# An encoder layer's feed-forward stage, with the normed rows of token blocks two to eight turned by DMA transposes instead of by TensorE

## The chip, the cores and the metric

The kernel runs on the 8 cores of one Trainium2 chip. Every core computes one of the 8 sequences of the batch, with the same program and without any exchange between the cores. The metric is the device time in microseconds (us) of the slowest core. The engines are called here as the profile calls them: PE is TensorE (PEld its weight loads), DVE is VectorE, ACT is ScalarE, POOL is GpSimd, and SPq is the queue from which SyncE issues DMAs.

## The reference, cut to what matters

One encoder layer on 4096 tokens of width 1024 per sequence. The first half (combined projection, attention, mLSTM) is untouched. The change lies in the second half:

```python
mix = jnp.concatenate([y_attn, y_mem], axis=-1) @ w_out[l]
x = x + g1[:, None, :] * mix
h = modulate(rms_norm(x, norm_ffn_g[l]), sh2, sc2)      # h * (1 + scale) + shift
ffn = (jax.nn.silu(h @ w_gate[l]) * (h @ w_up[l])) @ w_down[l]
x = x + g2[:, None, :] * ffn
return rms_norm(x, final_norm_g)
```

The hidden width is 2816, which is 22 groups of 128 columns (`NJ = 22`).

## The kernel before, in words

The instruction streams of the five engines are written out by hand, each in its own order, and meet only through semaphores. The feed-forward stage (`pe_stage5`, `act_stage5`, `dve_stage5`, `pool_stage5`, `sp_stage5`) takes about the last 1000 us of the span. It goes through 8 token blocks of 512 tokens, each 4 tiles of 128 tokens.

A block has two parts. In the **gate and up part**, PE computes for each of the 22 column groups the gate columns (L1549) and the up columns (L1555), 8 matmuls of 512 tokens each. The moving operand is `h2T`, the normed and modulated rows with the features on the partitions, [128, 8, 512] in bf16. It lies in the memory of `KT`, so the profile calls it s_KT. ACT takes the Silu of the gate columns (L1601), DVE multiplies with the up columns into `hid` (L1669). SP loads the two weight tiles of each group, 256 KB each, four groups ahead, into the rings `wgt` and `wut` (L1429, L1432).

In the **down part**, PE goes through the block's 4 token tiles: for each, two halves of 22 matmuls (`down`, L1522), and between them the output projection of the next block's tiles (`out_proj`, L1501). Beside it the next block's rows are made ready, one tile after another: DVE adds the residual (L1616, L1619), ACT takes the sum of squares (L1581), POOL makes the root (L1455, L1457), and DVE scales the row into `xn` (`norm1`, L1626). The four tiles `xn[0..3]`, [128 tokens, 1024] in bf16, lie in the memory of `Vaug`, so the profile calls them s_Vaug.

`xn` has the tokens on the partitions and `h2T` needs the features there, so the rows must be turned. Before the change PE does it in `turn` (L1511): 32 transposes of 128x128 into PSUM banks 0 to 3, placed between the two `down` halves of the fourth tile. ACT (L1588) and DVE (L1633) then each take four of the eight feature groups out of PSUM in `turned`, multiplying by `scale2` and adding `sh2` on the way, and write `h2T`. PE starts the next block's gate columns when both have finished (`ev5_act`, `ev5_dve`). The first block's rows are turned by PE in both kernels (L1535).

The order of SP's queue around the change is: the last weight tiles of a block, the mix rows of the next block (L1440), four residual loads (L1420), of which the third and fourth wait for DVE's residual of the next block's first and second tile, and then the first four pairs of weight tiles of the next block.

Of the kernel before, what the change touches and what calls it, by code (L numbers as in the profile page):

```python
# [18 lines left out]
NJ = 22  # L19
# [4 lines left out]
def build():  # L24
# [39 lines left out]
    with ExitStack() as es:  # L64
# [67 lines left out]
        with ExitStack() as pm:  # L132
# [502 lines left out]
            with ExitStack() as p2:  # L635
# [741 lines left out]
                Vflat = Vaug[:].rearrange("p c g d -> p (c g d)")  # L1377
                xn = [Vflat[:, i * 1024:(i + 1) * 1024] for i in range(4)]
                wd_in = sem("wd_in")
                wg_in, wu_in, ot_out = sems("wg_in", 4), sems("wu_in", 4), sems("ot_out", 2)  # L1380
                pe_g, pe_u, act_sg, dve_hid = sem("pe_g"), sem("pe_u"), sem("act_sg"), sem("dve_hid")
                pe_o, dve_r1, act_sq5, pool_n5, dve_xn5, pe_xT5 = (sem(n) for n in ("pe_o", "dve_r1", "act_sq5", "pool_n5", "dve_xn5", "pe_xT5"))
# [51 lines left out]
                def sp_stage5():  # L1434
                    def load_mix(tb):
                        sp.wait_ge(pe_o, 8 * tb)
                        k0 = 4 if tb < NH else 0
                        if tb == NH:
                            sp.wait_ge(yst_out, 16 * (32 - 4 * NH))
                        sp.dma_start(out=mb[:, k0:8, :], in_=mixv[:, k0:8, tb * 512:(tb + 1) * 512]).then_inc(mb_in, 16)  # L1440

                    for tb in range(NB):
                        for n in range(max(4, NJ * tb), NJ * (tb + 1)):
                            load_w(n)
                            if n == 8:
                                store_y(31)
                        if tb + 1 < NB:
                            load_mix(tb + 1)
                            for ti in range(4):
                                load_x5(4 * tb + 4 + ti)  # L1450
# [33 lines left out]
                def pe_stage5():  # L1484
                    def out_proj(tt):
                        tb, ti = tt // 4, tt % 4
                        if ti == 0:
                            pe.wait_ge(mb_in, 16 * (tb + 1))
                        for hf_ in range(2):
                            if tt >= 4:  # L1490
                                bank = 7 - hf_
                                pe.wait_ge(dve_r1, 3 * (tt - 1) + hf_ + 1)
                            else:
                                bank = (7, 5)[hf_] if tt == 2 else (4, 6)[hf_]
                                if tt >= 2:
                                    pe.wait_ge(dve_r1, 3 * (tt - 2) + hf_ + 1)
                                else:
                                    pe.wait_ge(dve_osb, 63 + hf_)
                            k0 = 4 if tb < NH else 0
                            for k in range(k0, 8):  # L1500
                                mm = pe.matmul(ps[bank][:, :], mb[:, k, ti * 128:(ti + 1) * 128], wo[:, k, hf_ * 512:(hf_ + 1) * 512],  # L1501
                                               start=(k == k0), stop=(k == 7))
                            mm.then_inc(pe_o, 1)

                    def turn(b):
                        pe.wait_ge(dve_xn5, 4 * b + 4)
                        for u in range(4):
                            for kk in range(2):
                                for i in range(4):
                                    k = 2 * u + kk  # L1510
                                    tr = pe.transpose(psb[u][:, kk * 512 + i * 128:kk * 512 + (i + 1) * 128], xn[i][:, k * 128:(k + 1) * 128], ident[:])  # L1511
                            tr.then_inc(pe_xT5, 1)

                    def down(tt, hf_):
                        tb, ti = tt // 4, tt % 4
                        if tt:
                            pe.wait_ge(dve_x2, 3 * (tt - 1) + hf_ + 1)
                        if ti == 0 and hf_ == 0:
                            pe.wait_ge(dve_osb, 64)
                            pe.wait_ge(dve_hid, NJ * (tb + 1))  # L1520
                        for j in range(NJ):
                            mm = pe.matmul(ps[4 + hf_][:, :], hid[:, j, ti * 128:(ti + 1) * 128], wdT[:, j, hf_ * 512:(hf_ + 1) * 512],  # L1522
                                           start=(j == 0), stop=(j == NJ - 1))
                        mm.then_inc(pe_d, 1)

                    out_proj(1)
                    turn_o(31, psb[0])
                    for tt in range(2, 4):
                        out_proj(tt)

                    pe.wait_ge(dve_yst, 32)
                    for i in range(4):
                        pe.wait_ge(dve_xn5, i + 1)
                        for k in range(8):
                            tr = pe.transpose(psb[k // 2][:, k % 2 * 512 + i * 128:k % 2 * 512 + (i + 1) * 128], xn[i][:, k * 128:(k + 1) * 128], ident[:])  # L1535
                            if i == 3 and k % 2 == 1:
                                tr.then_inc(pe_xT5, 1)
                    for tb in range(NB):
                        pe.wait_ge(ev5_act, 4 * (tb + 1))
                        pe.wait_ge(ev5_dve, 4 * (tb + 1))  # L1540
                        for j in range(NJ):
                            n = NJ * tb + j
                            bg = ps[2 * (j % 2)]
                            bu = ps[2 * (j % 2) + 1]
                            pe.wait_ge(wg_in[n % 4], 16 * (n // 4 + 1))
                            if j >= 2:
                                pe.wait_ge(act_sg, n - 1)
                            for k in range(8):
                                mm = pe.matmul(bg[:, :], wgt[n % 4][:, k * 128:(k + 1) * 128], h2T[:, k, :], start=(k == 0), stop=(k == 7))  # L1549
                            mm.then_inc(pe_g, 1)  # L1550
                            pe.wait_ge(wu_in[n % 4], 16 * (n // 4 + 1))
                            if j >= 2:
                                pe.wait_ge(dve_hid, n - 1)
                            for k in range(8):
                                mm = pe.matmul(bu[:, :], wut[n % 4][:, k * 128:(k + 1) * 128], h2T[:, k, :], start=(k == 0), stop=(k == 7))  # L1555
                            mm.then_inc(pe_u, 1)
                        if tb == 0:
                            pe.wait_ge(wd_in, 176)
                        more = tb + 1 < NB
                        for ti in range(4):  # L1560
                            tt = 4 * tb + ti
                            if more and ti < 3:
                                out_proj(tt + 4)
                            down(tt, 0)
                            if more and ti == 2:
                                out_proj(tt + 5)
                            if more and ti == 3:
                                turn(tb + 1)
                            down(tt, 1)

                def act_stage5():
# [9 lines left out]
                        act.activation(out=junk[:], in_=src, func=AF.Square, accum_out=(ss if kind == 5 else ss3)[:, tt:tt + 1]).then_inc(act_sq5, 1)  # L1581

                    def turned(b):
                        for u in (0, 2):
                            act.wait_ge(pe_xT5, 4 * b + u + 1)
                            for kk in range(2):
                                k = 2 * u + kk
                                act.activation(out=h2T[:, k, :], in_=psb[u][:, kk * 512:(kk + 1) * 512], func=AF.Identity,  # L1588
                                               scale=scale2[:, k:k + 1], bias=sh2[:, k:k + 1]).then_inc(ev5_act, 1)

                    for tt in range(4):
# [29 lines left out]
                def dve_stage5():  # L1621
                    def norm1(tt):
                        dve.wait_ge(pool_n5, 2 * tt + 2)
                        if tt >= 4:
                            dve.wait_ge(pe_xT5, tt // 4 * 4)
                        dve.tensor_scalar(xn[tt % 4][:], x1[:, (tt // 4) % 2, tt % 4, :], ss[:, tt:tt + 1], None, op0=ALU.mult).then_inc(dve_xn5, 1)  # L1626

                    def turned(b):
                        for u in (1, 3):
                            dve.wait_ge(pe_xT5, 4 * b + u + 1)  # L1630
                            for kk in range(2):
                                k = 2 * u + kk
                                dve.tensor_scalar(h2T[:, k, :], psb[u][:, kk * 512:(kk + 1) * 512], scale2[:, k:k + 1], sh2[:, k:k + 1],  # L1633
                                                  op0=ALU.mult, op1=ALU.add).then_inc(ev5_dve, 1)

                    def gated(tt, hf_):
# [138 lines left out]
```

## Time and profile before

| | |
|---|---|
| median of 3 runs | 2460.22 us (2458.56 to 2461.72) |
| the profiled execution's own time | 2461.01 us |
| its span (slowest core, core 2) | 2459.3 us |
| PE busy | 2244.9 us, 91% |
| ACT busy | 1357.6 us, 55% |
| DVE busy | 1100.4 us, 45% |
| POOL busy | 572.1 us, 23% |
| SP's DMA queue | 29.9% of 16 engines |

The span is the time from the first to the last instruction of the slowest core. The profiled execution takes 1.7 us more than its span. The page's slices show PE at nine tenths or more throughout the feed-forward stage. Times in a timeline are microseconds from the start of the span; a name in square brackets at a row's end tells how long the engine was idle before it and what ended that.

### The profile page before, as it was taken

The page shows a single profiled execution, that of the slowest core. Times are in us where ns is not written, and L with a number is a line of the kernel's source. Part 1 is how long each engine was busy: PE and PEld are TensorE (multiplying, and loading weights), DVE is VectorE, ACT ScalarE, POOL GpSimd, SP SyncE. Part 2 cuts the span into 40 slices and gives each one's busy share as a digit, 9 for nine tenths or more (in the row PEclk, how much of TensorE's full clock was granted, in tenths as well). Part 3 has the DMA queues.
Part 4 walks back from the last instruction along what each step waited for, and adds up shares of the span by engine and source line. Part 5 has one row for each costly group of instructions (what it writes and reads, how often), then busy time and mean ns, then how long its engine had stood idle before and what let it go on. Part 6 is the DMA issues. An engine that isn't in the chain of part 4 may idle for free.

```text
span 2459.3 us, 55047 instructions; the slowest of 8 cores (2443.4 to 2459.3 us)
## 1 busy us (share of the span) xinstructions
PE 2244.9 (91%) x19329; PEld 1180.1 (48%) x19478; DVE 1100.4 (45%) x2096; ACT 1357.6 (55%) x1739; POOL 572.1 (23%) x872
## 2 busy tenths in 40 slices
PE   2999999888899999999898879999999999999997
PEld 1444444444555565555555434444444444444443
DVE  2656665211256666666555432424242425252522
ACT  1455544799999999999999941212121212121210
POOL 2323332111334454444333300101010101010100
PEclk9999999999999999999999989999999999999998
DMA  9723331533545544434221374343434343435241
GB/s 168 166 84 91 102 88 43 128 67 87 102 114 115 121 109 111 105 86 124 66 80 61 98 159 139 117 140 125 141 125 142 121 145 120 146 120 155 103 138 43
DMA packets 135130, 276.46 MB, mean 112 GB/s; under 512 B 16592, under 2 KB 45520, under 8 KB 132944
## 3 DMA queue, kind: packets, MB, share of 16 engines
q1 hardware_dynamic: 114464, 218.26, 29.9%
q0 software_dynamic: 20400, 54.67, 11.9%
q8 instruction: 165, 2.70, 0.5%
q14 instruction: 101, 0.83, 0.1%
HBM read 253.56 MB, written 68.71 MB: 131 GB/s over the span
## 4 chain that ended last, share of the span: by engine, by line
PE 55%; ACT 28%; issue 6%; DMA 5%; DVE 3%; SPq 2%; POOL 1%; ACTq 1%; DVEq 0%; another core or an unknown queue 0%; POOLq 0%
ACT s_PT L1170 26%; PE psall L1549 12%; PE psall L1555 12%; PE psall L1522 8%; PE psall L356 6%; PE psall L993 3%; PE psall L374 2%; PE psall L1012 2%; DMA out<-s_x2b 2%; PE psall L383 2%; PE psall L363 2%; DMA s_x<-xa_s 2%; PE psall L1501 1%; PE psall L388 1%; DMA s_convb<-convbT 1%
## 5 line engine op out<-in xcount | busy, mean ns | idle before, releaser
L1170 ACT ACTIVATE s_PT<-psall 128x1024 bf16<-128x1024 f32 x1024 | 944.6, 1101 | 11.3 <-PE psall L993 9.3
L993 PE MATMUL psall<-s_q_t,s_KT 64*128 64x512 bf16 x2048 | 402.2, 385 | 93.6 <-ACT s_PT L1170 85.9
L1601 ACT ACTIVATE s_sg<-psall 128x512 f32<-128x512 f32 x176 | 104.9, 596 | 465.2 <-PE psall L1549 465.2
L1012 PE MATMUL psall<-s_Vaug,s_PT 128*128 128x65 bf16 x8192 | 342.8, 195 | 3.4 <-issue 2.7
L1012 PEld LDWEIGHTS psall<-s_Vaug,s_PT 128*128 128x128 bf16 x8192 | 280.3, 98 | 121.0 <-issue 120.2
L1549 PE MATMUL psall<-s_KT,s_wgt 128*128 128x512 bf16 x1379 | 331.3, 380 | 5.8 <-ACT s_KT L1588 2.6
L1555 PE MATMUL psall<-s_KT,s_wut 128*128 128x512 bf16 x1381 | 330.0, 379 | 1.4
L1669 DVE TENSOR_TENSOR s_hid<-s_sg,psall 128x512 bf16<-128x512 f32 x176 | 120.8, 687 | 452.4 <-PE psall L1555 445.6
L1522 PE MATMUL psall<-s_wdT,s_hid 128*128 128x512 bf16 x1375 | 307.4, 379 | 5.0 <-DVE s_x2b L1643 2.3
L1549 PEld LDWEIGHTS psall<-s_KT,s_wgt 128*128 128x128 bf16 x1408 | 137.6, 98 | 172.5 <-issue 8.8
L1522 PEld LDWEIGHTS psall<-s_wdT,s_hid 128*128 128x128 bf16 x1408 | 136.9, 98 | 169.3 <-issue 6.1
L1555 PEld LDWEIGHTS psall<-s_KT,s_wut 128*128 128x128 bf16 x1408 | 137.9, 98 | 166.5 <-issue 0.8
L993 PEld LDWEIGHTS psall<-s_q_t,s_KT 64*128 64x128 bf16 x2048 | 111.0, 92 | 217.7 <-issue 177.6
L356 PE MATMUL psall<-s_hT,s_win 128*128 128x512 bf16 x753 | 170.0, 379 | 6.5 <-ACT s_so_st L522 4.5
L1455 POOL TENSOR_SCALAR s_ss<-s_ss 128x1 f32<-128x1 f32 x32 | 15.0, 470 | 629.1 <-ACT s_junk L1581 628.8
L929 POOL TENSOR_SCALAR s_Cf<-s_Pf,s_EG 128x129 bf16<-128x129 f32 x124 | 60.7, 490 | 298.4 <-DVE s_Pf L1237 278.5
L356 PEld LDWEIGHTS psall<-s_hT,s_win 128*128 128x128 bf16 x768 | 74.3, 98 | 94.2 <-issue 9.4
L1254 DVE COPY s_Hraw<-psall 128x258 f32<-128x258 f32 x128 | 54.5, 426 | 136.2 <-PE psall L1062 135.7
L1581 ACT ACTIVATE s_junk<-s_x 128x1024 bf16<-128x1024 f32 x32 | 33.8, 1057 | 116.3 <-DVE s_x L1619 116.3
L1461 POOL TENSOR_SCALAR s_ss<-s_ss 128x1 f32<-128x1 f32 x32 | 18.4, 574 | 311.0 <-ACT s_junk L1581 311.0
L1581 ACT ACTIVATE s_junk<-s_x2b 128x1024 bf16<-128x1024 f32 x16 | 16.9, 1057 | 123.4 <-DVE s_x2b L1647 123.4
L935 POOL TENSOR_SCALAR s_Cb<-s_Pb,s_EG 128x129 bf16<-128x129 f32 x124 | 48.5, 391 | 145.9 <-DVE s_Pb L1247 120.8
(182 smaller groups left out, 2725.1 us busy)
## 6 DMA issues: line engine op xcount, KB each, us to landing
s_wgt<-wg_s SPq DMA_DIRECT2D x176, 256.0 KB, 2.7
s_wut<-wu_s SPq DMA_DIRECT2D x176, 256.0 KB, 2.7
s_xt<-x SPq DMA_DIRECT2D x36, 512.0 KB, 7.7
s_xt<-xa_s SPq DMA_DIRECT2D x26, 512.0 KB, 4.8
s_xt<-w_ada POOLq DMA_DIRECT2D x32, 256.0 KB, 5.3
s_QK<-qk_s SPq DMA_DIRECT2D x32, 256.0 KB, 4.6
out<-s_Osb POOLq DMA_DIRECT2D x16, 512.0 KB, 3.4
out<-s_x2b POOLq DMA_DIRECT2D x16, 512.0 KB, 4.0
```

The costliest lines, as they stand in the source:

```text
L356: mm = pe.matmul(ps[4 + n % 2][:, :], win[:, k, FMC + f * 128:FMC + (f + 1) * 128], hT[tb % 2][:, k, :], start=(k == 0), stop=(k == 7))
L929: pool.tensor_scalar(Cf[:, (i + 1) % 4, :], Pf[i % 2][:], EG[:, 0, i, j:j + 1], 0.0, op0=ALU.mult, op1=ALU.add).then_inc(pool_cf, 1)
L993: mm = pe.matmul(ps[2 * sl + e][:, :], KT[hp:hp + 64, kt * 128:(kt + 1) * 128], q_t[qb % 2][hp:hp + 64, pr, :], start=True, stop=True)
L1012: mm = pe.matmul(ps[4 + 2 * e][:, qs * 65:(qs + 1) * 65], PT[g % 6][:, e * 512 + qs * 128:e * 512 + (qs + 1) * 128], Vaug[:, kt, e, :], st ...
L1170: act.activation(out=PT[g % 6][:], in_=psall[:, sl * 1024:(sl + 1) * 1024], func=AF.Exp, scale=0.125).then_inc(act_exp, 1)
L1254: dve.tensor_copy(Hraw[(I // 8) % 2][:, n % 8].rearrange("p d v -> p (d v)"), FBs[I % 2][:, 0:258]).then_inc(dve_raw, 1)
L1522: mm = pe.matmul(ps[4 + hf_][:, :], hid[:, j, ti * 128:(ti + 1) * 128], wdT[:, j, hf_ * 512:(hf_ + 1) * 512], start=(j == 0), stop=(j == N ...
L1549: mm = pe.matmul(bg[:, :], wgt[n % 4][:, k * 128:(k + 1) * 128], h2T[:, k, :], start=(k == 0), stop=(k == 7))
L1555: mm = pe.matmul(bu[:, :], wut[n % 4][:, k * 128:(k + 1) * 128], h2T[:, k, :], start=(k == 0), stop=(k == 7))
L1581: act.activation(out=junk[:], in_=src, func=AF.Square, accum_out=(ss if kind == 5 else ss3)[:, tt:tt + 1]).then_inc(act_sq5, 1)
L1601: act.activation(out=sg[n % 2][:], in_=ps[2 * (j % 2)][:, :], func=AF.Silu).then_inc(act_sg, 1)
L1669: dve.tensor_tensor(out=hid[:, j, :], in0=sg[n % 2][:], in1=ps[2 * (j % 2) + 1][:, :], op=ALU.mult).then_inc(dve_hid, 1)
```

## The change

For blocks two to eight, `turn` leaves PE's stream and goes into SP's. SP waits until the up columns of the block before are done (`pe_u`), so that `h2T` is free, and then, tile by tile as `xn` becomes ready (`dve_xn5`), issues 8 DMA transposes of 128x128 from `xn[i]` straight into the place of `h2T`. They are 32 per block, 224 in all, each adding 16 to the new semaphore `xT_in`. In SP's order they stand between the first four and the fifth pair of weight tiles of the block. ACT and DVE wait for all 32 and scale and shift `h2T` in place. DVE writes the next `xn` when `xT_in` shows that the old one was read.

```diff
+                    def turn(b):
+                        sp.wait_ge(pe_u, NJ * b)
+                        for i in range(4):
+                            sp.wait_ge(dve_xn5, 4 * b + i + 1)
+                            for k in range(8):
+                                sp.dma_start(out=h2T[:, k, i * 128:(i + 1) * 128], in_=xn[i][:, k * 128:(k + 1) * 128], transpose=True).then_inc(xT_in, 16)
+
                     for tb in range(NB):
                         for n in range(max(4, NJ * tb), NJ * (tb + 1)):
+                            if tb and n == NJ * tb + 4:
+                                turn(tb)
                             load_w(n)
...
-                    def turn(b):
-                        pe.wait_ge(dve_xn5, 4 * b + 4)
-                        for u in range(4):
-                            for kk in range(2):
-                                for i in range(4):
-                                    k = 2 * u + kk
-                                    tr = pe.transpose(psb[u][:, kk * 512 + i * 128:kk * 512 + (i + 1) * 128], xn[i][:, k * 128:(k + 1) * 128], ident[:])
-                            tr.then_inc(pe_xT5, 1)
...
-                            if more and ti == 3:
-                                turn(tb + 1)
                             down(tt, 1)
...
                     def turned(b):
+                        if b:
+                            act.wait_ge(xT_in, 512 * b)
                         for u in (0, 2):
-                            act.wait_ge(pe_xT5, 4 * b + u + 1)
+                            if b == 0:
+                                act.wait_ge(pe_xT5, u + 1)
                             for kk in range(2):
                                 k = 2 * u + kk
-                                act.activation(out=h2T[:, k, :], in_=psb[u][:, kk * 512:(kk + 1) * 512], func=AF.Identity,
+                                act.activation(out=h2T[:, k, :], in_=h2T[:, k, :] if b else psb[u][:, kk * 512:(kk + 1) * 512], func=AF.Identity,
                                                scale=scale2[:, k:k + 1], bias=sh2[:, k:k + 1]).then_inc(ev5_act, 1)
...
                         dve.wait_ge(pool_n5, 2 * tt + 2)
-                        if tt >= 4:
-                            dve.wait_ge(pe_xT5, tt // 4 * 4)
+                        if 4 <= tt < 8:
+                            dve.wait_ge(pe_xT5, 4)
+                        elif tt >= 8:
+                            dve.wait_ge(xT_in, 512 * (tt // 4 - 1))
```

DVE's `turned` is changed as ACT's is.

Two places of the order. On PE, at the end of a block's down part, before:

```order
L1522 MATMUL psall<-s_wdT,s_hid 128x512 [waits dve_x2]
L1522 MATMUL psall<-s_wdT,s_hid 128x512 x21
L1511 MATMUL psall<-s_ident,s_Vaug 128x128 [waits dve_xn5]
L1511 MATMUL psall<-s_ident,s_Vaug 128x128 x31
L1522 MATMUL psall<-s_wdT,s_hid 128x512 [waits dve_x2]
L1522 MATMUL psall<-s_wdT,s_hid 128x512 x21
L1549 MATMUL psall<-s_KT,s_wgt 128x512 [waits ev5_act,ev5_dve,wg_in2]
L1549 MATMUL psall<-s_KT,s_wgt 128x512 x7
```

and the same place after the change, where the line numbers are one higher:

```order
L1523 MATMUL psall<-s_wdT,s_hid 128x512 [waits dve_x2]
L1523 MATMUL psall<-s_wdT,s_hid 128x512 x21
L1523 MATMUL psall<-s_wdT,s_hid 128x512 [waits dve_x2]
L1523 MATMUL psall<-s_wdT,s_hid 128x512 x21
L1550 MATMUL psall<-s_KT,s_wgt 128x512 [waits ev5_act,ev5_dve,wg_in2]
L1550 MATMUL psall<-s_KT,s_wgt 128x512 x7
```

The 32 transposes are gone, and with them PE's wait for `xn`; the two halves of `down` follow each other, and the gate columns still wait for ACT's and DVE's part of `h2T`. On SP, at the start of block two, before:

```order
L1429 DMA s_wgt0<-wg_s 128x1024 [waits pe_g]
L1432 DMA s_wut0<-wu_s 128x1024 [waits pe_u]
L1429 DMA s_wgt1<-wg_s 128x1024 [waits pe_g]
L1432 DMA s_wut1<-wu_s 128x1024 [waits pe_u]
L1429 DMA s_wgt2<-wg_s 128x1024 [waits pe_g]
```

and after the change:

```order
L1433 DMA s_wut1<-wu_s 128x1024 [waits pe_u]
L1448 DMA_TRANSPOSE s_KT<-s_Vaug 128x128 [waits pe_u,dve_xn5]
L1448 DMA_TRANSPOSE s_KT<-s_Vaug 128x128 x7
L1448 DMA_TRANSPOSE s_KT<-s_Vaug 128x128 [waits dve_xn5]
L1448 DMA_TRANSPOSE s_KT<-s_Vaug 128x128 x7
L1448 DMA_TRANSPOSE s_KT<-s_Vaug 128x128 [waits dve_xn5]
L1448 DMA_TRANSPOSE s_KT<-s_Vaug 128x128 x7
L1448 DMA_TRANSPOSE s_KT<-s_Vaug 128x128 [waits dve_xn5]
L1448 DMA_TRANSPOSE s_KT<-s_Vaug 128x128 x7
L1430 DMA s_wgt2<-wg_s 128x1024 [waits pe_g]
```

The 32 transposes stand between the fourth and the fifth pair of weight tiles, eight behind each wait for a tile of `xn`. ACT at the same place, after the change:

```order
L1580 ACTIVATE s_junk,s_ss<-s_Osb 128x1024 [waits dve_x2,act_sq5]
L1590 ACTIVATE s_KT<-s_KT,s_modT,s_scale 128x512 [waits xT_in]
L1590 ACTIVATE s_KT<-s_KT,s_modT,s_scale 128x512 x3
L1580 ACTIVATE s_junk,s_ss<-s_x2b 128x1024 [waits dve_x2,act_sq5]
L1603 ACTIVATE s_sg<-psall 128x512 [waits pe_g,dve_hid] x22
```

Where ACT's first and third activation waited for PE's transposes one PSUM bank at a time, the first one now waits for all 32 DMA transposes.

## Rows read from the trace of the kernel before

**Rows 1.** PE's waits, 1500 to 2459: total us, times, longest

```profile
PE psall L1549 <- DVE s_KT L1633: 1.5, 3, 0.8
```

**Rows 2.** Timeline, second block end: start, us, engine, line, operation

```profile
1675.00 0.75 DVE L1626 TENSOR_SCALAR s_Vaug<-s_x,s_ss 128x1024 bf16<-128x1024 f32 x1 [1.28 <-POOL s_ss L1457]
...
1687.80 0.76 DVE L1626 TENSOR_SCALAR s_Vaug<-s_x,s_ss 128x1024 bf16<-128x1024 f32 x1 [0.93 <-POOL s_ss L1457]
...
1694.79 0.75 DVE L1626 TENSOR_SCALAR s_Vaug<-s_x,s_ss 128x1024 bf16<-128x1024 f32 x1 [0.92 <-POOL s_ss L1457]
...
1696.33 1.95 PE L1511 MATMUL psall<-s_ident,s_Vaug 128*128 128x128 bf16 x32
1697.04 2.78 ACT L1588 ACTIVATE s_KT<-psall,s_modT,s_scale 128x512 bf16<-128x512 bf16 x4 [1.87 <-PE psall L1511]
...
1698.12 4.91 PE L1522 MATMUL psall<-s_wdT,s_hid 128*128 128x512 bf16 x21
1700.55 0.69 DVE L1643 TENSOR_TENSOR s_x2b<-psall,s_g2b 128x512 f32<-128x512 f32 x1 [5.01 <-DMA out<-s_x2b]
1701.16 1.89 DVE L1633 TENSOR_SCALAR s_KT<-psall,s_scale,s_modT 128x512 bf16<-128x512 bf16 x4
...
1703.31 1.89 PE L1549 MATMUL psall<-s_KT,s_wgt 128*128 128x512 bf16 x8 [0.28 <-DVE s_KT L1633]
```

**Rows 3.** Instruction groups, 1500 to 2459: count, busy, mean ns, idle before

```profile
L1511 PE MATMUL psall<-s_ident,s_Vaug 128*128 128x128 bf16 x224 | 13.6, 219 | 0.0
```

**Rows 4.** Timeline of the SP queue at the same block end

```profile
1643.17 28.87 SPq L1420 DMA_DIRECT2D s_xt<-xa_s  x4
...
1673.56 0.99 SPq L1432 DMA_DIRECT2D s_wut<-wu_s  x1
...
1676.02 0.40 SPq L1429 DMA_DIRECT2D s_wgt<-wg_s  x1
1676.51 0.40 SPq L1432 DMA_DIRECT2D s_wut<-wu_s  x1
```

**Rows 5.** Timelines of the first and last block end

```profile
1551.87 0.40 SPq L1432 DMA_DIRECT2D s_wut<-wu_s  x1
...
1579.50 1.67 PE L1549 MATMUL psall<-s_KT,s_wgt 128*128 128x512 bf16 x7 [0.79 <-DVE s_KT L1633]
...
2296.23 0.49 SPq L1432 DMA_DIRECT2D s_wut<-wu_s  x1
...
2326.94 1.24 PE L1549 MATMUL psall<-s_KT,s_wgt 128*128 128x512 bf16 x5
```

**Rows 6.** Stretches of time: engines' busy us, clock, DMA share, GB/s

```profile
1676.91:1682.00 5.09, 4.54 (x22) 1.92 (x21) 2.37 (x3) 0.00 (x0) 0.00 (x0) 1.00 1.02 385
1682.00:1684.00 2.00, 1.95 (x10) 0.88 (x9) 1.83 (x4) 1.15 (x2) 0.40 (x1) 1.00 0.10 36
```

**Rows 7.** DMA issues: count, KB each, median us to landing

```profile
s_wut<-wu_s SPq DMA_DIRECT2D x176, 256.0 KB, 2.7
...
qk_s<-s_qk_st SPq DMA_DIRECT2D x60, 128.0 KB, 1.9
...
vm_s<-s_v_st SPq DMA_DIRECT2D x32, 129.0 KB, 4.1
```

**Rows 8.** PE timeline, then stretches, at the stage's start

```profile
1454.10 1.87 PE L1549 MATMUL psall<-s_KT,s_wgt 128*128 128x512 bf16 x4 [2.60 <-ACT s_KT L1588]
...
1457.46 2.06 PE L1555 MATMUL psall<-s_KT,s_wut 128*128 128x512 bf16 x8
1459.36 1.89 PE L1549 MATMUL psall<-s_KT,s_wgt 128*128 128x512 bf16 x8
1461.08 1.89 PE L1555 MATMUL psall<-s_KT,s_wut 128*128 128x512 bf16 x8
...
1454.00:1456.00 2.00, 1.87 (x4) 0.72 (x6) 0.00 (x0) 0.00 (x0) 0.00 (x0) 0.50 0.03 8
...
1458.00:1460.00 2.00, 2.00 (x11) 0.88 (x9) 0.19 (x1) 1.63 (x2) 0.00 (x0) 1.00 0.49 131
```

More of the change, by code:

```diff
@@ L1379, in build @@
                 wd_in = sem("wd_in")
+                xT_in = sem("xT_in")
                 wg_in, wu_in, ot_out = sems("wg_in", 4), sems("wu_in", 4), sems("ot_out", 2)
@@ L1623, in norm1 @@
                         dve.wait_ge(pool_n5, 2 * tt + 2)
-                        if tt >= 4:
-                            dve.wait_ge(pe_xT5, tt // 4 * 4)
+                        if 4 <= tt < 8:
+                            dve.wait_ge(pe_xT5, 4)
+                        elif tt >= 8:
+                            dve.wait_ge(xT_in, 512 * (tt // 4 - 1))
                         dve.tensor_scalar(xn[tt % 4][:], x1[:, (tt // 4) % 2, tt % 4, :], ss[:, tt:tt + 1], None, op0=ALU.mult).then_inc(dve_xn5, 1)
                     def turned(b):
+                        if b:
+                            dve.wait_ge(xT_in, 512 * b)
                         for u in (1, 3):
-                            dve.wait_ge(pe_xT5, 4 * b + u + 1)
+                            if b == 0:
+                                dve.wait_ge(pe_xT5, u + 1)
                             for kk in range(2):
                                 k = 2 * u + kk
-                                dve.tensor_scalar(h2T[:, k, :], psb[u][:, kk * 512:(kk + 1) * 512], scale2[:, k:k + 1], sh2[:, k:k + 1],
+                                dve.tensor_scalar(h2T[:, k, :], h2T[:, k, :] if b else psb[u][:, kk * 512:(kk + 1) * 512], scale2[:, k:k + 1], sh2[:, k:k + 1],
                                                   op0=ALU.mult, op1=ALU.add).then_inc(ev5_dve, 1)
```

## The prediction

> **What bounds the kernel now.** I read the page and the waits of PE first, then the timeline of one block end, then SP's queue at the same place, then the DMA issues, and last the stretch in which PE's clock was low. The profiled execution took 2461.0 us around a span of 2459.3 us on core 2 (the table of times); the median of the runs shown, 2460.2 us, is 0.8 us lower, so terms read from this execution can be added to either. In the feed-forward stage PE has hardly a wait: before the gate columns it waited for DVE's part of the operand in three of the seven block ends, 1.5 us in all [rows 1]. So what PE must do sets the time there, and anything that makes PE wait is added to it in full.
>
> The seven block ends are where the change acts. In the second of them the four tiles of normed rows come at 1662.8, 1675.8, 1688.6 and 1695.5 us (start plus length of L1626). PE turns them from 1696.3 for 1.95 us, while ACT takes its four groups out in 2.78 us behind it, and PE goes through the last half of `down` from 1698.1. DVE stands behind an output store until 1700.6, scales its four groups from 1701.2 to 1703.1, and the gate columns begin at 1703.3, G below [rows 2]. Thus the turning costs PE 1.95 us a block, 13.6 us over the seven [rows 3], and the evacuation by ACT lies beside `down`.
>
> **What the change removes.** At most 7 x 1.95 = 13.6 us of PE. Even that is not all to be had: DVE's gated product would still wait for the store until 1700.6 and then need 0.6 us plus its scaling, so the gate columns could begin at best about 1 us earlier in such a block end. The end of `down` moves to about 1701.1.
>
> **What it adds, and from when.** SP can't begin with the transposes when the first tile of `xn` is ready. Its queue stands in the residual loads until 1672.0 and then issues eight weight tiles, the last of which is out at 1676.9, F below [rows 4]. G - F is 26.4 us here, 27.2 and 30.2 us in the first and the last block end [rows 4, 5]; the other four lie between 25.3 and 26.5, and the mean of the seven is 26.7. At F two tiles of `xn` are ready, the third follows at F + 11.7 and the fourth at F + 18.6.
>
> Nor can the transposes move data from F on. The eight weight tiles just issued keep the DMA engines full, at 385 GB/s and a DMA share of 1.02 up to 1682.0; after that the share is 0.10 [rows 6]. The transposes stand behind them in the same queue, so I let the first one start at F + 5.1.
>
> The duration of one 128x128 transpose, T, is in no row. From below it is the issue of a plain DMA, 0.39 to 0.40 us on SP [rows 4, 5], with 0.49 us from the start of one to the start of the next: then the engines keep up and SP's issuing sets the pace. From above it is one transfer waiting for the landing of the one before: 1.9 us for the 128 KB store, 2.7 us for a weight tile [rows 7]. The nearest row in shape is the store of `vm_s`: 129 KB in 512 runs of 258 bytes, landing in 4.1 us where a 128 KB store in 128 longer runs takes 1.9 us [rows 7]. A transpose is 128 runs of 256 bytes, a quarter of that: 4.1 / 4 = 1.03 us, and 0.10 us for the step between two issues. I take T = 1.13 us, because the length of the runs is the one thing by which the rows can tell the transposes from the weight tiles.
>
> With that, two tiles take until F + 5.1 + 16 x 1.13 = F + 23.2, when the other two have long been ready, so the queue never waits for `xn` and only the sum counts:
>
> - drain of the weight tiles: 5.1
> - 32 x 1.13 = 36.2
> - landing of the last one: 0.9 (1.9 us for the 128 KB store less 1.03 of transfer)
> - ACT's four groups, none of which may start before all 32 have landed: 0.2 to be woken, 2.78 [rows 2], 0.25 until PE starts: 3.2. Before they lay beside `down`, now nothing covers them. DVE's four (1.89 us [rows 2]) lie beside ACT's. That both read bf16 from SBUF now and not from PSUM could change these by some tenths either way.
>
> The gate columns begin at F + 45.4 where they began at F + 26.7: 18.7 us later per block, the removed 1.95 us already in it. PE would be idle from 1701.1 to about 1722, and then it starts cold. At the stage's own start, after stretches of idleness, the first eight gate matmuls took from 1454.10 to 1457.46, 3.36 us at a granted clock of 0.50 (1.2 GHz), and the next eight 1.90; from 1458 on the clock was 1.00 (2.4 GHz) and eight took 1.72 [rows 8], all differences of starts. That is 1.8 us more per start. Per block 18.7 + 1.8 = 20.5 us, times 7 is 143.5, and 2461.0 + 143.5 = 2604.5 us.
>
> **What lies behind the new waits.** Behind SP's wait for `xn` stand the weight tiles of the fifth group. They wait for the first gate columns anyway, and all transposes have been issued by then, so they cost nothing more. DVE, behind `xT_in`, has the final scaling of the third tile, the gated product, the residual and the last scaling, and ACT the square before its first Silu. DVE is through its four groups about 1 us before ACT and so about 1 us before the gate columns, where it was 0.3 us before them [rows 2]; these come no later against PE than before. The wait that `norm1` takes on `xT_in` is met almost a whole block before.
>
> **The skill beside the rows.** The vm_s row puts a quarter of its transfer at 1.03 us, and the sum goes by that. The Trainium skill ("VectorE: DVE Perf Modes", section "The three transpose paths") gives 1309 ns for a crossbar transpose of 128x128 bf16 against 390 ns on TensorE, which speaks against this change; an estimate by that page is 32 x 0.18 = 5.7 us more per block, about 2644 us.
>
> **The rivals.**
>
> *B, the issue counts, not the short runs.* T lies under 0.8 us, and where the engines keep up wholly it is the 0.49 us from one issue to the next. I price that end; the other end, 0.8 us, is the forecast's lower edge. Then 24 transposes are out at F + 5.1 + 11.8 = F + 16.9, before the fourth tile of `xn` is ready at F + 18.9 on average (G less the 7.8 us of the second block end [rows 2]). From there 7 x 0.49 = 3.4 to the issue of the last, 1.9 to 2.7 to land, 3.2 for ACT: F + 27.4 to F + 28.2, or 0.7 to 1.5 us per block later than before, 2466 to 2471 us. For it: weight tiles move at 385 GB/s [rows 6], and 32 KB at that rate are 0.09 us. Against it: the runs are short, and both sides of the transfer lie in SBUF, of which no row shows one. The Trainium skill ("Advanced Engine Details and Errata", section "X-Bar Transpose (TRN2)") states that transposing DMAs are as fast as regular ones, 350 to 400 GB/s; that is this rival, and no row here bears on it.
>
> *C, the other side: not slower.* The place is the stretch from the fourth `xn` to the gate columns, 7.8 us. If 8 T + landing + ACT's share fit in it with some tenths to spare, PE's 1.95 us are gained, up to DVE's bound above. With ACT's 3.2 and 1.9 for the landing this needs T under 0.39 us, under every step seen between two issues on SP, or an ACT that scales from SBUF a good deal faster. The gain is up to 1.1 us in a block end with DVE's wait, so about 8 us: 2453 us.
>
> *D, one at a time.* Each transpose waits for the one before to land, T = 1.9 to 2.7: the sum becomes 5.1 + 60.8 + 3.2 - 26.7 + 1.8 = 44.2 us to 69.8 us per block, 2771 to 2950 us. For it: the SP queue has shown single issues of 0.99 us when it was pressed [rows 4]. Against it: plain DMAs on this queue overlap freely.
>
> **How the numbers follow.** My forecast, T between 0.8 and 1.5 us, has 0.70, and its own range is 2530 us (5.1 + 25.6 + 0.9 + 3.2 - 26.7 + 1.8 = 9.9 per block, 69 in all) to 2687 us (T = 1.5: 32.3 per block, 226 in all). B has 0.12, C 0.03, D and all that lies over T = 1.5 has 0.15. The range is 2515 to 2740 us, which takes in the forecast's own range, something for a shorter drain below and the T up to 1.7 above, and leaves out most of B, C and D. About 0.2% (5 us) is what a measurement of this kernel can tell from no change. Faster by more is C, 0.03. Within it lies the lower edge of B (2466 us is 5 us up) with a PE time removed that is not fully lost, 0.05. Slower is the rest, 0.92.
>
> **What the profile after would show.** The number to look for first is the step between two transposes on SP within a series: 1.13 says the forecast, 0.49 B, about 2 D. Then: the first transpose near F, and whether it or its successor is held for some 5 us by the weight tiles; PE idle for about 20 us before the first gate columns of blocks two to eight, released by ACT and not by DVE; the first eight gate matmuls at half clock; ACT's four groups in about 2.8 us with SBUF as their source; blocks one to eight otherwise as long as before. The forecast is wrong if the step is under 0.7 us, or if SP reaches the transposes at another time than F.

## The result, and the profile after

The changed kernel takes 2616.57 us (median of 4 runs) against 2460.59 us: slower, with a ratio of 1.0637 and a 95% interval of 1.0621 to 1.0653. In some executions, whatever the kernel, one die shows a lower granted clock and takes longer; the 2711.7 us among these four is one (the median without it is 2615.02 us), and such executions are left out of all ratios and of the times below. The forecast was 2604.5 us.

The page of the changed kernel, with its span, PE's share, the granted clock over the span and the chain that ended last:

```profile
span 2616.4 us, 54840 instructions; the slowest of 8 cores (2602.3 to 2616.4 us)
...
PE 2251.5 (86%) x19108; PEld 1172.0 (45%) x19254; DVE 1099.0 (42%) x2096; ACT 1359.8 (52%) x1739; POOL 571.6 (22%) x872
...
PEclk9999999999999999999999898989899898989898
...
PE 49%; ACT 26%; SPq 11%; issue 6%; DMA 4%; DVE 2%; ACTq 1%; POOL 0%; DVEq 0%; another core or an unknown queue 0%; POOLq 0%
...
ACT s_PT L1170 24%; PE psall L1550 12%; PE psall L1556 12%; SPq L1448 10%; PE psall L356 6%; PE psall L1523 4%; PE psall L993 3%; PE psall L374 2%; PE psall L1012 2%; PE psall L383 2%; DMA s_win<-w_in 2%; PE psall L363 2%; DMA s_x<-xa_s 1%; PE psall L1511 1%; PE psall L388 1%
```

PE's share fell from 91% to 86%. SP's issuing of the transposes (SPq L1448) is now 10% of the chain, and the clock row has a slice under nine tenths at each of the seven block ends. What PE waited for (total us, times, longest):

```profile
PE psall L1550 <- ACT s_KT L1590: 156.0, 7, 24.2
```

It was 1.5 us in three block ends, behind DVE [rows 1]; now it is 156.0 us in all seven, behind ACT. The first block end of the changed kernel, in the timeline:

```profile
1553.17 0.69 SPq L1433 DMA_DIRECT2D s_wut<-wu_s  x1
1554.02 41.06 SPq L1448 DMA_TRANSPOSE s_KT<-s_Vaug  x32
...
1562.73 14.41 PE L1523 MATMUL psall<-s_wdT,s_hid 128*128 128x512 bf16 x64
...
1570.35 0.76 DVE L1630 TENSOR_SCALAR s_Vaug<-s_x,s_ss 128x1024 bf16<-128x1024 f32 x1 [0.58 <-POOL s_ss L1467]
...
1596.30 2.93 ACT L1590 ACTIVATE s_KT<-s_KT,s_modT,s_scale 128x512 bf16<-128x512 bf16 x4 [25.23 <-DMA s_KT<-s_Vaug]
1596.32 1.38 DVE L1640 TENSOR_SCALAR s_KT<-s_KT,s_scale,s_modT 128x512 bf16<-128x512 bf16 x4 [18.51 <-DMA s_KT<-s_Vaug]
```

SP issues the eighth weight tile until 1553.9, F, and then one unbroken series of 32 transposes until 1595.1. The fourth tile of `xn` was ready at 1571.1 and PE ended `down` at 1577.1. For 18.5 us, from 1577.8 on, nothing worked but SP. ACT and DVE both start at 1596.3, and PE starts when ACT ends. From F to the gate columns it is 45.8 us, where it was 27.2 in this block end [rows 5] and 26.7 on average.

The whole goes through these terms, taken from the two profiled executions. The span grew from 2459.3 to 2616.4 us, 157.1 us. PE's wait ahead of the gate columns grew by 156.0 - 1.5 = 154.5 us. The transposes that PE no longer makes are worth 13.6 us [rows 3]. What is left is 157.1 - 154.5 + 13.6 = 16.2 us or 2.3 us per block. PE's slow start after the idle time accounts for it. PE in the first block end, and in the second:

```profile
1599.62 3.57 PE L1550 MATMUL psall<-s_KT,s_wgt 128*128 128x512 bf16 x8 [22.48 <-ACT s_KT L1590]
1602.99 3.09 PE L1556 MATMUL psall<-s_KT,s_wut 128*128 128x512 bf16 x8
1605.92 1.89 PE L1550 MATMUL psall<-s_KT,s_wgt 128*128 128x512 bf16 x8
```

```profile
1748.20 3.57 PE L1550 MATMUL psall<-s_KT,s_wgt 128*128 128x512 bf16 x8 [24.22 <-ACT s_KT L1590]
1751.56 2.20 PE L1556 MATMUL psall<-s_KT,s_wut 128*128 128x512 bf16 x8
1753.60 1.89 PE L1550 MATMUL psall<-s_KT,s_wgt 128*128 128x512 bf16 x8
```

By differences of starts, the first 16 matmuls took 1605.92 - 1599.62 = 6.3 us in the one and 1753.60 - 1748.20 = 5.4 us in the other; at full clock 16 take 3.45. In all seven block ends of this core they took 4.9 to 6.3 us, together 16.5 us more than at full clock, where the sum leaves 16.2. In the kernel before they took 3.45 us in each. The stretches of time over the same block end (the last three numbers of a row are granted clock, DMA share and GB/s):

```profile
1556.00:1558.00 2.00, 2.00 (x11) 0.89 (x10) 2.00 (x3) 1.03 (x2) 0.00 (x0) 1.00 1.02 377
...
1580.00:1590.00 10.00, 0.00 (x0) 0.00 (x0) 0.00 (x0) 0.00 (x0) 0.00 (x0) 0.58 0.11 23
1590.00:1596.00 6.00, 0.00 (x0) 0.00 (x0) 0.00 (x0) 0.00 (x0) 0.00 (x0) 0.50 0.13 27
1599.00:1601.00 2.00, 1.38 (x4) 0.58 (x5) 1.72 (x2) 0.25 (x2) 0.00 (x0) 0.50 0.00 0
...
1605.00:1607.00 2.00, 2.00 (x10) 0.84 (x9) 0.69 (x1) 0.00 (x0) 0.00 (x0) 0.90 0.90 359
```

The clock had fallen to 0.50 (1.2 GHz) while PE was idle. It stood at 0.50 still from 1599 to 1601, under the first gate matmuls, and at 0.90 from 1605 to 1607.

### The profile page after: what moved, and what is told of

Same layout as the page of the kernel before. It is cut to its first block, busy times and chain, and to the rows that moved or that the text cites. A ratio compares the mean times of both kernels' runs of the same rounds, so it can differ in the third digit from the quotient of the medians.

```text
span 2616.4 us, 54840 instructions; the slowest of 8 cores (2602.3 to 2616.4 us)
## 1 busy us (share of the span) xinstructions
PE 2251.5 (86%) x19108; PEld 1172.0 (45%) x19254; DVE 1099.0 (42%) x2096; ACT 1359.8 (52%) x1739; POOL 571.6 (22%) x872
## 4 chain that ended last, share of the span: by engine, by line
PE 49%; ACT 26%; SPq 11%; issue 6%; DMA 4%; DVE 2%; ACTq 1%; POOL 0%; DVEq 0%; another core or an unknown queue 0%; POOLq 0%
ACT s_PT L1170 24%; PE psall L1550 12%; PE psall L1556 12%; SPq L1448 10%; PE psall L356 6%; PE psall L1523 4%; PE psall L993 3%; PE psall L374 2%; PE psall L1012 2%; PE psall L383 2%; DMA s_win<-w_in 2%; PE psall L363 2%; DMA s_x<-xa_s 1%; PE psall L1511 1%; PE psall L388 1%
## 5 line engine op out<-in xcount | busy, mean ns | idle before, releaser
L1550 PE MATMUL psall<-s_KT,s_wgt 128*128 128x512 bf16 x1381 | 342.9, 390 | 160.6 <-ACT s_KT L1590 158.6
L1556 PE MATMUL psall<-s_KT,s_wut 128*128 128x512 bf16 x1379 | 335.9, 384 | 1.5
L1590 ACT ACTIVATE s_KT<-s_KT,s_modT,s_scale 128x512 bf16<-128x512 bf16 x28 | 20.5, 801 | 174.5 <-DMA s_KT<-s_Vaug 174.5
```

## The step between two transposes: queue or engines

The issue rows of the transposes (ns min/median/max, who waited, and the time to landing), and the first and the last one of the first series:

```profile
L1448 SPq DMA_TRANSPOSE s_KT<-s_Vaug x224: 1093/1232/2892, 1554.0 to 2477.5; - x112
...
  ACT s_KT L1590: 174.5, 7
...
DMA to landing us min/median/max: 2.2/2.3/7.4
```

```profile
1554.02 1.19 SPq L1448 DMA_TRANSPOSE s_KT<-s_Vaug  x1
...
1593.85 1.23 SPq L1448 DMA_TRANSPOSE s_KT<-s_Vaug  x1
```

One takes 1.23 us and the next follows 0.04 us later, a step of 1.27 us, nearly the same at the start of the series, when the DMA engines were full (377 GB/s from 1556 to 1558), and at its end, when they were nearly idle: a share of 0.11 and 23 GB/s from 1580 to 1590. So the prediction's reason for T, the time that the engines need for short runs, was in doubt at once. The landings speak against it too. The first four transposes of the series, issued at 1554.0, 1555.3, 1556.5 and 1557.8, land 6.1, 5.0, 4.0 and 2.9 us later, so all between 1560.1 and 1560.7 and about 0.2 us apart: they had piled up behind the weight tiles, and once these were through, a transpose of 32 KB took 0.2 us and not 1.27. Two theories were set against each other. Q: the 1.27 us are the queue's own, per transpose instruction, whatever it moves. R: they are the engines' time for 128 short runs, and go with the bytes.

**One transpose per token tile.** The same 256 KB per tile in one instruction, so 4 and not 32 per block (the waits on `xT_in` count 64 per block and not 512):

```diff
-                            for k in range(8):
-                                sp.dma_start(out=h2T[:, k, i * 128:(i + 1) * 128], in_=xn[i][:, k * 128:(k + 1) * 128], transpose=True).then_inc(xT_in, 16)
+                            sp.dma_start(out=h2T[:, :, i * 128:(i + 1) * 128], in_=xn[i], transpose=True).then_inc(xT_in, 16)
```

> The changed kernel, with one DMA transpose of 128x1024 per token tile in the place of eight of 128x128: 4 per block, the same bytes and runs. Two theories of the 1.27 us from one transpose to the next. Q: the hold is the queue's own, per instruction, whatever it moves. R: it is the time that the engines need for the 128 short runs, and goes with the bytes. Q expects single issues of about 1.3 us, the last transposes issued as soon as the fourth xn is ready (about 17.3 us after the eighth weight tile, F) and landed 2.3 to 3.5 us later, gate columns at F + 23 to F + 25, the PE idle before them under 2 us, no half clock, 2450 to 2462 us in all. R expects about 8 x 1.27 = 10 us per instruction, gate columns near F + 45 and about 2615 us.

Measured: 2455.94 us, ratio to the kernel before 0.9981 (0.9968 to 0.9994), within what Q expected. Its issue rows, the first block end, and PE's waits before the gate columns:

```profile
L1447 SPq DMA_TRANSPOSE s_KT<-s_Vaug x28: 1232/1312/4394, 1549.8 to 2313.4; - x28
...
1549.81 1.39 SPq L1447 DMA_TRANSPOSE s_KT<-s_Vaug  x1
...
1551.30 4.39 SPq L1447 DMA_TRANSPOSE s_KT<-s_Vaug  x1
...
1567.55 1.23 SPq L1447 DMA_TRANSPOSE s_KT<-s_Vaug  x1
...
1570.68 2.93 ACT L1589 ACTIVATE s_KT<-s_KT,s_modT,s_scale 128x512 bf16<-128x512 bf16 x4 [3.24 <-DMA s_KT<-s_Vaug]
1573.34 0.69 DVE L1649 TENSOR_TENSOR s_x2b<-psall,s_g2b 128x512 f32<-128x512 f32 x1 [5.85 <-DMA out<-s_x2b]
1573.94 1.37 DVE L1639 TENSOR_SCALAR s_KT<-s_KT,s_scale,s_modT 128x512 bf16<-128x512 bf16 x4
...
1575.60 1.89 PE L1549 MATMUL psall<-s_KT,s_wgt 128*128 128x512 bf16 x8 [2.09 <-DVE s_KT L1639]
...
PE psall L1549 <- DVE s_KT L1639: 5.2, 4, 2.1
PE psall L1549 <- ACT s_KT L1589: 4.0, 3, 1.4
```

Q holds. Eight times the bytes are issued in 1.31 us (median) where 32 KB took 1.23, and they land 3.0 us after the issue at best, where 32 KB take 2.2. The transpose of the fourth tile is issued at 1567.6 and ACT starts at 1570.7, 3.1 us later. The gate columns begin at 1575.6, 25.9 us after F (1549.7), a microsecond later than Q expected: DVE's groups stood behind the gated product, and that behind an output store until 1573.3. The same rows show a second thing: the second transpose of the block held the queue for 4.39 us. In all seven block ends the first was held 1.4 to 3.9 us and the second 3.2 to 4.4, while the third and the fourth, which come alone, took 1.23 us each. The second stands behind the weight tiles and also right behind another large transpose, and no run separates the two. In the series of 128x128 nothing like it was seen in the first block end, and 2.89 us was the longest of all 224.

**Two feature groups per transpose.** 16 instructions of 128x256 per block, otherwise as the changed kernel (the waits on `xT_in` count 256 per block):

```diff
-                            for k in range(8):
-                                sp.dma_start(out=h2T[:, k, i * 128:(i + 1) * 128], in_=xn[i][:, k * 128:(k + 1) * 128], transpose=True).then_inc(xT_in, 16)
+                            for k in range(0, 8, 2):
+                                sp.dma_start(out=h2T[:, k:k + 2, i * 128:(i + 1) * 128], in_=xn[i][:, k * 128:(k + 2) * 128], transpose=True).then_inc(xT_in, 16)
```

> The changed kernel with 16 transposes of 128x256 per block in the place of 32 of 128x128. Q (a hold per instruction): still 1.27 us from one to the next; the first three tiles are out at F + 15.3, the last four start when the fourth xn is ready, landing at about F + 23.4, gate columns at F + 26.5 to F + 27.5, about where they were in the kernel before: 2455 to 2475 us. R (time by bytes): 2.5 us from one to the next and about 2615 us.

Measured: 2488.24 us, ratio 1.0106 (1.0069 to 1.0143), two runs. The issue rows, PE's wait, and PE's idle time and start in the first block end:

```profile
L1448 SPq DMA_TRANSPOSE s_KT<-s_Vaug x112: 1152/1216/2237, 1549.2 to 2348.3; - x112
...
PE psall L1550 <- ACT s_KT L1590: 30.1, 7, 4.8
...
1574.00:1576.40 2.40, 0.00 (x0) 0.00 (x0) 2.40 (x5) 2.08 (x3) 0.00 (x0) 1.00 0.00 0
...
1578.40:1580.40 2.00, 2.00 (x7) 0.62 (x5) 0.05 (x1) 1.39 (x3) 0.89 (x3) 0.50 0.03 6
```

The issue is as Q has it: 1.22 us for double the bytes. The time is 13 us over the range that was written down, a miss in the pricing. The gate columns begin at F + 29.2 on average where F + 26.5 to 27.5 was expected. PE is idle for 4.3 us on average per block end, and after that it starts at half clock too. By the terms used above, 30.1 us of waits, less 13.6 of turning and the 1.5 of before, leave 13.4 of the 28.4 us by which the profiled core's span (2487.7 us) lies over the one of before, 1.9 per block, for the slow start, which the expectation had left out. Read directly, the first 16 matmuls of the seven block ends took 15.5 us more than at full clock.

**Plain copies in the place of transposes.** The same 32 pieces of 128x128 to the same places, but copied and not turned, so the block's operand is not the right one and only the time counts:

```diff
-                                sp.dma_start(out=h2T[:, k, i * 128:(i + 1) * 128], in_=xn[i][:, k * 128:(k + 1) * 128], transpose=True).then_inc(xT_in, 16)
+                                sp.dma_start(out=h2T[:, k, i * 128:(i + 1) * 128], in_=xn[i][:, k * 128:(k + 1) * 128]).then_inc(xT_in, 16)
```

> The changed kernel with the 32 transposes per block replaced by 32 plain DMA copies of the same 128x128 pieces to the same places, so the rows are not turned and only the time counts. R (short runs, SBUF on both sides) expects 1.0 to 1.3 us from one issue to the next and 2580 to 2620 us. Q (the hold belongs to the transpose instruction) expects the step of a plain DMA, 0.4 to 0.5 us, and gate columns at F + 25 to F + 28: 2455 to 2475 us.

Measured: 2493.34 us, ratio 1.0127 (1.0091 to 1.0163), two runs.

```profile
L1448 SPq DMA_DIRECT2D s_KT<-s_Vaug x224: 464/586/1844, 1554.8 to 2352.4; - x112
...
PE psall L1550 <- ACT s_KT L1590: 28.7, 7, 4.7
```

Here the instruction alone is exchanged, with run length, bytes and places as before. One issue takes 0.59 us (median) and not 1.23. So R falls: 128 runs of 256 bytes from SBUF to SBUF don't need 1.2 us of the engines, and half of the step (0.63 us from one copy to the next, and not 1.27) belongs to the transpose instruction. Q's own figure, 0.4 to 0.5 us, was too low, and the time came out 18 us over the range: the gate columns began at F + 29.1 on average and not at F + 25 to F + 28, with 28.7 us of waits, each followed by a slow start.

## PE kept warm

The changed kernel with extra matmuls in PE's idle time, whose result is overwritten:

```diff
                     for tb in range(NB):
+                        for r in range(96 if tb else 0):
+                            pe.matmul(ps[0][:, :], hid[:, r % NJ, 0:128], wdT[:, r % NJ, 0:512], start=True, stop=True)
                         pe.wait_ge(ev5_act, 4 * (tb + 1))
```

> The changed kernel with 96 extra matmuls of 512 columns (20.7 us at full clock, their result is overwritten) after the last half of down in blocks one to seven, in PE's idle time of about 22 us. If the cold start after the idle time costs what the trace shows (the first 16 matmuls of a block in 5.4 to 6.3 us in the place of 3.45), the clock stays at 1.00, the first eight gate matmuls take 1.7 us, and the whole gets shorter by 7 x 2.0 to 2.8 = 14 to 20 us: 2597 to 2603 us. If the half clock has no part in the loss, about 2616 us.

Measured: 2611.29 us (two runs), 3.7 us less than the changed kernel's 2615.02. Between 14 and 20 had been expected, so this is a miss, and the intervals of the two ratios overlap (1.0606, 1.0566 to 1.0646, against 1.0637). The time is that of the slowest core, and the gain differs from core to core. PE on core 0, the slowest, in the first block end:

```profile
1597.04 2.55 PE L1552 MATMUL psall<-s_KT,s_wgt 128*128 128x512 bf16 x8 [2.04 <-ACT s_KT L1592]
1599.38 2.96 PE L1558 MATMUL psall<-s_KT,s_wut 128*128 128x512 bf16 x8
1602.18 1.89 PE L1552 MATMUL psall<-s_KT,s_wgt 128*128 128x512 bf16 x8
```

and on core 5:

```profile
1595.99 1.89 PE L1552 MATMUL psall<-s_KT,s_wgt 128*128 128x512 bf16 x8 [1.28 <-ACT s_KT L1592]
1597.72 1.89 PE L1558 MATMUL psall<-s_KT,s_wut 128*128 128x512 bf16 x8
```

On core 5 the extra matmuls end 1.3 us before the gate columns and the first eight of these take 1.73 us, at full clock. On core 0 they end 2.0 us before, and the first 16 take 1602.18 - 1597.04 = 5.1 us, so part of the slow start came back, in four of its seven block ends.

Core 5 is the cleaner test. There PE's waits before the gate columns were 6.9 us in all and at most 1.8, and the first 16 matmuls took 3.45 us in all seven block ends. In the changed kernel they took 4.7 to 6.3 us on the same core, 15.9 us more in all, and its span went from 2609.6 to 2594.4 us, 15.2 less. A core's span differs by 10 us and more between executions (core 5 of the changed kernel: 2599.4 to 2609.6), so the 15.9 us are the firmer figure: 2.3 us per block, as read above, and more than the 1.8 us of the prediction. Over the eight cores the mean of the two middle spans fell from 2608.05 to 2596.55 us in the profiled executions, and it was 2607.0 to 2608.1 in the three of the changed kernel and 2596.6 and 2599.4 in the two of this one. That the half clock has no part in the loss is excluded.

## A version that beats both

From the profile of one transpose per tile: PE still waited 5.2 us behind DVE, whose groups stood behind the gated product and so behind an output store, and 4.0 us behind ACT, whose four groups take 2.93 us. Two edits: DVE's groups go ahead of that product, and for blocks two to eight ACT takes three groups and DVE five.

```diff
-                            gated(t0 + 3, 0)
                             turned(tb + 1)
+                            gated(t0 + 3, 0)
...
                                 k = 2 * u + kk
+                                if b and k == 5:
+                                    continue
...
-                        pe.wait_ge(ev5_act, 4 * (tb + 1))
-                        pe.wait_ge(ev5_dve, 4 * (tb + 1))
+                        pe.wait_ge(ev5_act, 4 + 3 * tb)
+                        pe.wait_ge(ev5_dve, 4 + 5 * tb)
```

DVE's loop takes group 5 beside its own four.

> One transpose of 128x1024 per token tile as before, and two edits for what PE then still waits for (9.2 us over seven block ends, for DVE's groups held behind the output store and for ACT's four groups of 2.93 us): DVE scales its groups ahead of the gated product of the fourth tile, and of the eight groups of blocks two to eight ACT takes three and DVE five. Theory: ACT 2.2 us and DVE 1.7 us after the landing end by the time that PE ends down, so the 9.2 us go and PE's waits before the gate columns are under 1.5 us in all: about 9 us under the run with one transpose per tile, 2446 to 2451 us, ratio 0.994 to 0.997 against the kernel before. Rival: the gain of that run is noise or is given back elsewhere (DVE and ACT late in the next block's first groups): ratio 0.998 to 1.000.

Measured: 2449.65 us, ratio 0.9963 (0.9951 to 0.9976). The second block end, and PE's wait in all seven:

```profile
1687.09 14.41 PE L1522 MATMUL psall<-s_wdT,s_hid 128*128 128x512 bf16 x66
...
1699.12 2.22 ACT L1591 ACTIVATE s_KT<-s_KT,s_modT,s_scale 128x512 bf16<-128x512 bf16 x3 [3.27 <-DMA s_KT<-s_Vaug]
1699.13 1.70 DVE L1640 TENSOR_SCALAR s_KT<-s_KT,s_scale,s_modT 128x512 bf16<-128x512 bf16 x5 [3.21 <-DMA s_KT<-s_Vaug]
...
1701.70 1.89 PE L1549 MATMUL psall<-s_KT,s_wgt 128*128 128x512 bf16 x8 [0.20 <-issue]
...
PE psall L1549 <- ACT s_KT L1591: 2.2, 4, 0.6
```

ACT's three groups (2.22 us) and DVE's five (1.70 us) start together when the last transpose has landed. PE's wait fell from 9.2 to 2.2 us; under 1.5 had been expected, the rest is ACT's. This is the fastest version, 0.37% faster than the kernel before, which is small but clear of the interval.

**The order alone, with one transpose per tile.** The first of the two edits without the second:

> As the run with one transpose per tile, with DVE's groups ahead of the gated product of the fourth tile, ACT and DVE four groups each. ACT's 2.93 us then set the end in all seven block ends: PE waits about 1.3 us each in five and less in two, 7 to 8 us in all, 1 to 3 us gained of the 9.2: 2454 to 2456 us.

Its time rests on one execution, 2450.33 us, under the 2454 to 2456 that were expected; it has no interval and decides nothing. Its profile shows PE's wait:

```profile
PE psall L1549 <- ACT s_KT L1589: 6.5, 6, 1.3
```

6.5 us behind ACT where 7 to 8 were expected, and none behind DVE. What sets the end there is ACT's share, and the split into three and five takes 4.3 us more of PE's wait away, by one profiled execution of each.

**The order alone, in the kernel before.** The control: PE turns the rows, DVE's groups go ahead of the gated product.

> The kernel before (transposes on PE), with only DVE's groups ahead of the gated product of the fourth tile. PE waited there 1.5 us in all, so at most that is gained: 2458 to 2461 us, no difference that can be measured. If it came out like the run with both edits, the gain of that one would be the order's and not that of the turning taken off PE.

Measured: 2455.91 us, ratio 0.9991 (0.9980 to 1.0001), which can't be told from no change. So the order alone doesn't give the 0.9963, and the two intervals don't meet; but it may hold up to some 5 us of the 9, and the share that comes from taking the turning off PE is bounded by these two intervals only. The split of the groups was not tried in the kernel before. In the profile of this run PE has no wait before the gate columns any more, so there was none left for it to take.

## Why the prediction was right, and where it wasn't

The sign, the mechanism of the queue as a bound, and the size were right: 143.5 us forecast, 156 measured. Two terms of the sum were wrong and nearly cancelled, and that the sum comes so near is luck to that extent.

- *SP reaches the transposes at F, after the residual loads and eight weight tiles*: right, 1554.02 after a last weight tile that ends at 1553.86.
- *"I let the first one start at F + 5.1"*: this step failed. The weight tiles did keep the engines full, but SP issued the small transposes behind them from 1554.02 on with the usual step, so the drain lay beside the issuing and added next to nothing: single transposes were held up to 2.9 us, and the seven series are 0.3 to 2.3 us longer than 32 steps of 1.27 us. The landings show it, 7.4 us at most where the median is 2.3. With 128x1024 the second one was held 3.2 to 4.4 us; why was not tried.
- *T = 1.13 us because of short runs*: this step failed too. The size was off by 0.14 us (1.27 measured in an undisturbed step, 1.31 on average over the seven series), and the reason was wrong. It is the queue's time for one transpose instruction, as the runs with 128x256 and 128x1024 show, while plain copies with the same runs take 0.59 us. Together: 5.1 + 36.2 = 41.3 us forecast, 41.1 to 43.1 us measured for the seven series, 41.9 on average. A kernel with another number of pieces, or without the weight tiles ahead, would have been forecast badly by this sum.
- *0.9 us for the last landing*: ACT starts 1.2 us after the last issue ends, where 0.9 + 0.2 were given.
- *ACT's 2.78 us, uncovered, and DVE beside it*: right in kind. The groups of the two (count, busy, mean ns, idle before):

```profile
L1590 ACT ACTIVATE s_KT<-s_KT,s_modT,s_scale 128x512 bf16<-128x512 bf16 x28 | 20.5, 801 | 174.5 <-DMA s_KT<-s_Vaug 174.5
...
L1640 DVE TENSOR_SCALAR s_KT<-s_KT,s_scale,s_modT 128x512 bf16<-128x512 bf16 x28 | 9.7, 409 | 137.9 <-DMA s_KT<-s_Vaug 137.9
```

  and in the kernel before:

```profile
L1588 ACT ACTIVATE s_KT<-psall,s_modT,s_scale 128x512 bf16<-128x512 bf16 x28 | 19.5, 775 | 13.1 <-PE psall L1511 13.1
...
L1633 DVE TENSOR_SCALAR s_KT<-psall,s_scale,s_modT 128x512 bf16<-128x512 bf16 x28 | 13.2, 535 | 0.0
```

  ACT went from 775 to 801 ns although it now reads SBUF, and DVE from 535 to 409 ns. The ACT series of four takes 2.93 us where 2.78 were given.
- *18.7 us later gate columns*: 46.4 us on average from the start of the series to the gate columns, and so about 19.8 us later than before.
- *1.8 us for the cold start*: 2.3 to 2.4 measured. The first 16 matmuls took 5.26 us at the stage's own start, from which the term was taken [rows 8], and 4.9 to 6.3 us in the seven block ends here. One start was thus taken for all, and they differ.
- *No cost behind the new waits*: right; apart from the 156.0 us PE has no new wait of size.

Of the rivals, B (the engines keep up, issue counts) came nearest in mechanism: the engines do keep up and the issue counts. But it priced the issue of a transpose as that of a plain DMA, 0.49 us, and with that it missed by 145 us. Its condition nearly came true in the run with plain copies, and there it missed too: it gave 5 to 10 us over the kernel before, and 33 were measured, as it had neither the step of 0.63 us nor a slow start in it. D would have needed a step of 1.9 us, C one under 0.39.

The trace gives 1.27 us from one 128x128 transpose to the next; by the Trainium skill ("VectorE: DVE Perf Modes", section "The three transpose paths") it is 1309 ns, and the trace agrees within 3%. Here it is a price per instruction, though: 128x1024 took 1.31 us to issue. The estimate by that page, 2644 us, came out 27 us high, as it stood on top of the 5.1 us of drain, which were 36 us over the seven blocks. A single 128x128 transpose holds the queue for 1.23 us and a plain copy of the same piece for 0.59. The Trainium skill ("Advanced Engine Details and Errata", section "X-Bar Transpose (TRN2)") states that transposing DMAs are as fast as regular ones, and of the transfers the traces show the same: once the weight tiles are through, the piled-up transposes land about 0.2 us apart, and the piled-up copies 0.2 to 0.3. What is slower is the issuing. 32 KB in 0.2 us are about 160 GB/s, and no run here shows a transpose at the 350 to 400 GB/s that the section gives.

## What to carry to other kernels

Count the instructions that a move puts on a DMA queue, and price them by the queue, not by bytes: with 224 transposes of 1.27 us this kernel was 156 us slower, with 28 of 1.31 us over the same bytes it was no slower. When two uncovered steps follow a landing on two engines, divide them so that both end together. A wait on PE of several us has a second price, the slow start behind it: with pairs, all 56 block ends of the eight cores had PE idle for 3.3 to 6.3 us and then lost another 1.3 to 2.9 us, while with one transpose per tile, where PE was idle for at most 2.1 us, 55 of 56 lost nothing.

## What the runs showed that was not expected

A DMA transpose holds SP's queue for 1.22 to 1.31 us (medians) at 32, 64 and 256 KB, with the DMA engines at a share of 0.11. In the first block end the queue issued 32 KB transposes at that pace although the DMA engines were full (377 GB/s), while 256 KB transposes were held there for up to 4.39 us. ACT is not faster from SBUF than from PSUM in this form (801 and 775 ns for 128x512 bf16), DVE is (409 and 535 ns). In the run with pairs PE was idle for 4 us before the gate columns; the granted clock still read 1.00 in that time (1574.0 to 1576.4) and 0.50 from 1578.4, under the matmuls that followed.
